# Half of the adaLN product on VectorE instead of TensorE, two chunks ahead

**Profiler page.** The page is one execution under the profiler, slowest core; times in us unless marked ns, Lnnn a source line. Parts: engine busy times, 40 slices in busy tenths (PEclk is TensorE's granted clock), DMA queues, the critical chain, the costliest instruction groups (busy, mean ns, idle before and its releaser), DMA issues.

```text
span 186.7 us, 2950 instructions; the slowest of 8 cores (184.0 to 186.7 us)
## 1 busy us (share of the span) xinstructions
PE 167.2 (90%) x1141; PEld 121.6 (65%) x1141; DVE 91.4 (49%) x179; ACT 70.9 (38%) x143; POOL 44.7 (24%) x39
## 2 busy tenths in 40 slices
PE   5929989999999999689689999999999699989980
PEld 5927755667766875223578988978777567766520
DVE  0182234634345401299981000677859788874303
ACT  2271142412333209951431203634691632444410
POOL 4000630333332207410740502231313330000001
PEclk9995599999999999999999999999999999999997
DMA  4999999999999952999992736603355035950001
GB/s 115 245 285 334 355 329 321 330 346 289 313 321 324 323 211 59 333 291 312 308 387 90 259 126 206 233 14 112 112 210 187 0 112 168 289 223 0 5 0 56
DMA packets 13566, 39.81 MB, mean 213 GB/s; under 512 B 2032, under 2 KB 2416, under 8 KB 13552
## 3 DMA queue, kind: packets, MB, share of 16 engines
q1 hardware_dynamic: 13408, 39.57, 65.1%
q10 hardware_dynamic: 144, 0.05, 0.1%
HBM read 39.35 MB, written 0.26 MB: 212 GB/s over the span
## 4 chain that ended last, share of the span: by engine, by line
PE 33%; DVE 22%; issue 22%; DMA 10%; ACT 9%; POOL 1%; SPq 0%; POOLq 0%; DVEq 0%; ACTq 0%
PE bank L772 8%; PE bank L774 7%; PE bank L773 7%; DMA raw<-in_w2nd 6%; DMA xT<-in_xT 4%; PE bank L799 4%; ACT t_swap L368 4%; DVE B L581 4%; DVE gacc L705 3%; DVE ssum L511 2%; PE bank L898 2%; DVE negm L721 2%; ACT w_hi L349 1%; PE bank L787 1%; ACT prob L464 1%
## 5 line engine op out<-in xcount | busy, mean ns | idle before, releaser
L314 POOL TENSOR_TENSOR w_lo<-raw,w_hi 128x768 fp32r<-128x768 f32 (+2 forms) x24 | 37.2, 1552 | 90.2 <-ACT w_hi L349 90.2
L772 PE MATMUL bank<-h_hi,w_hi 128*128 128x512 f32 x64 | 26.6, 416 | 1.3 <-DVE h_lo L548 1.3
L774 PE MATMUL bank<-h_hi,w_lo 128*128 128x512 f32 x64 | 25.2, 394 | 0.0
L773 PE MATMUL bank<-h_lo,w_hi 128*128 128x512 f32 x64 | 25.1, 391 | 0.0
L349 ACT ACTIVATE w_hi<-raw 128x768 fp32r<-128x768 f32 (+2 forms) x24 | 16.7, 697 | 17.9 <-DMA raw<-in_w2nd 12.1
L772 PE MATMUL bank<-w_hi,h_hi 128*128 128x264 f32 (+1 forms) x64 | 22.9, 358 | 0.0
L774 PE MATMUL bank<-w_hi,h_lo 128*128 128x264 f32 (+1 forms) x64 | 21.6, 337 | 0.0
L773 PE MATMUL bank<-w_lo,h_hi 128*128 128x264 f32 (+1 forms) x64 | 21.6, 337 | 0.0
L354 ACT ACTIVATE h_hi<-xT,shift 128x512 fp32r<-128x512 f32 x8 | 5.8, 722 | 31.9 <-DVE xT L543 27.3
L867 PE MATMUL bank<-raw,h_own 128*64 128x512 f32 x64 | 14.7, 598 | 2.8 <-ACT gates L378 2.5
L816 PE MATMUL bank<-q_bd 128*128 128x128 f32 x68 | 12.0, 349 | 5.4 <-DVE ssum L511 3.3
(11 more groups left out here) (175 smaller groups left out, 252.3 us busy)
## 6 DMA issues: line engine op xcount, KB each, us to landing
raw<-in_ada SPq DMA_DIRECT2D x16, 512.0 KB, 13.0
raw<-in_wq SPq DMA_DIRECT2D x8, 512.0 KB, 12.7
raw<-in_wz SPq DMA_DIRECT2D x8, 512.0 KB, 8.2
raw<-in_gate SPq DMA_DIRECT2D x8, 512.0 KB, 3.7
raw<-in_wo SPq DMA_DIRECT2D x8, 512.0 KB, 8.8
raw<-in_w SPq DMA_DIRECT2D x8, 384.0 KB, 12.2
raw<-in_w2nd SPq DMA_DIRECT2D x8, 260.0 KB, 10.5
raw<-in_fv SPq DMA_DIRECT2D x8, 256.0 KB, 4.5
```

Of the source, the lines that this page charges most:

```text
L314: pool.tensor_tensor(w_lo[:, s, 0:w], raw[:, UNIT[u] % NRAW, 0:w], w_hi[:, s, 0:w].bitcast(F32), ALU.subtract).then_inc(split_done, 1)
L772: pe.matmul(dst, l_hi, r_hi, start=start, stop=False)
L773: pe.matmul(dst, l_hi, r_lo, start=False, stop=False)
L774: return pe.matmul(dst, l_lo, r_hi, start=False, stop=stop)
```

**Old kernel.**

| what | before |
|---|---|
| runs, us | 188.42, 197.41, 187.23 (median 188.42) |
| the profiled execution, us | 188.45 |
| its span in the profile, us | 186.7 |
| TensorE busy | 167.2 us (90%), 1,141 matmuls |
| VectorE busy | 91.4 us (49%), 179 instructions |
| ScalarE busy | 70.9 us (38%) |
| GpSimd busy | 44.7 us (24%) |
| DMA | 39.81 MB, mean 213 GB/s |

**Computes.**

```python
# hybrid_layer, per layer
shift, scale, gate = jnp.split(jax.nn.silu(c) @ w_ada + b_ada, 3, axis=-1)
h = rms_norm(x, g_pre) * (1.0 + scale[:, None, :]) + shift[:, None, :]
proj = h @ w_in
...
(fq, fk, fv, ff, fz, nq, kc, vc, ks, vs, kw, vw, ng, nz) = jnp.split(proj, offsets, axis=-1)
...
o_fox = fox_attention(heads(fq, FOX_HEADS), heads(fk, FOX_HEADS), heads(fv, FOX_HEADS), log_f)
...
o_nsa = nsa_attention(q_n, kc_c, vc_c, ...)
...
y = jnp.concatenate([y_fox, y_nsa], axis=-1) @ w_out
return x + gate[:, None, :] * rms_norm(y, g_post)
```

**Modification.** Of each chunk's two units TensorE now takes only the first, in eight matmul records. VectorE takes the second (`ada_half`): one scaling and three multiply-adds over 256 columns, which leave 128 partial sums, one per partition, for each of the 256 columns in `ada_acc`. `ada_copy` adds `ada_acc` to the bank, the bank weighted by 1/32 since each band holds its sum in 32 equal rows, and the reduction behind the transposes goes over all 128 columns of each transpose instead of four. `ada_half` of chunk c+2 stands behind `ada_copy` of chunk c+1 in VectorE's order, and the slot of the second unit is released by VectorE instead of TensorE.

```diff
--- before.py
+++ after.py
@@ -169,6 +169,7 @@
             ssum = sb("ssum", [P, XW], F32, early)
             rstd = sb("rstd", [P, XW], F32, early)
             ada_sb = sb("ada_sb", [P, 2 * P], F32, early)
+            ada_acc = sb("ada_acc", [P, 2 * P], F32, early)
             ada_col = sb("ada_col", [P, 2], F32, early)
             var = sb("var", [P, NT + 1], F32, early)
             rstd_col = sb("rstd_col", [P, NT + 1], F32, early)
@@ -203,6 +204,7 @@
         sq_done, sq_added, var_ready, var_done, root_done, rstd_ready, rstd_done = (sem(n) for n in (
             "sq_done", "sq_added", "var_ready", "var_done", "root_done", "rstd_ready", "rstd_done"))
         tanhc_done, silc_done = sem("tanhc_done"), sem("silc_done")
+        ada_added = sem("ada_added")
         ada_ready, ada_copied, col_ready, xm_done, xo_done = (sem(n) for n in (
             "ada_ready", "ada_copied", "col_ready", "xm_done", "xo_done"))
         h_hi_done, own_done, h_cut = sem("h_hi_done"), sem("own_done"), sem("h_cut")
@@ -238,7 +240,7 @@
 
         released = {}
         for _k in range(KD):
-            released["ada", 2 * _k], released["ada", 2 * _k + 1] = (ada_ready, _k + 1), (ada_ready, _k + 1)
+            released["ada", 2 * _k], released["ada", 2 * _k + 1] = (ada_ready, _k + 1), (ada_added, 4 * _k + 4)
             released["wq", _k] = (q_used, _k + 1)
             released["gate", _k] = (gate_acc, _k + 1)
             released["wz", _k] = (z_used, _k + 1)
@@ -510,10 +512,29 @@
                     dve.wait_ge(sq_added, k - 1)
                 dve.tensor_tensor(ssum[:, :], ssum[:, :], sq[:, k % 2, :], ALU.add).then_inc(sq_added, 1)
 
+            def ada_half(c):
+
+                dve.wait_ge(silc_done, 1)
+                u = ("ada", 2 * c + 1)
+                dve.wait_ge(raw_landed[UNIT[u] % NRAW], landed(u))
+                if c:
+                    dve.wait_ge(ada_copied, c)
+                w = raw[:, UNIT[u] % NRAW, :]
+                for j in range(4):
+                    tile = w[:, 256 * j:256 * j + 256]
+                    if j == 0:
+                        dve.tensor_scalar(ada_acc[:, :], tile, silc[:, 0, 4:5], None, ALU.mult).then_inc(ada_added, 1)
+                    else:
+                        dve.wait_ge(ada_added, 4 * c + j)
+                        dve.scalar_tensor_tensor(ada_acc[:, :], tile, silc[:, 0, 4 + j:5 + j], ada_acc[:, :], ALU.mult, ALU.add)\
+                           .then_inc(ada_added, 1)
+
             def ada_copy(c):
 
                 dve.wait_ge(ada_ready, c + 1)
-                dve.tensor_copy(ada_sb[:, :], ADA_BANK[:, 0:2 * P]).then_inc(ada_copied, 1)
+                dve.wait_ge(ada_added, 4 * c + 4)
+                dve.scalar_tensor_tensor(ada_sb[:, :], ADA_BANK[:, 0:2 * P], 1.0 / 32, ada_acc[:, :], ALU.mult, ALU.add)\
+                   .then_inc(ada_copied, 1)
 
             dve.memset(var[:, NT:NT + 1], 1.0).then_inc(var_done, 1)
             dve.wait_ge(var_done, 1)
@@ -525,9 +546,7 @@
 
             def modulate(c):
                 dve.wait_ge(col_ready, c + 1)
-
-                link(dve.tensor_reduce(ada_col[:, :], MISC_BANK[:, 0:2 * P].rearrange("p (i j r) -> p i j r", i=2, j=4)[:, :, :, 0],
-                                       AX_X, ALU.add))
+                link(dve.tensor_reduce(ada_col[:, :], MISC_BANK[:, 0:2 * P].rearrange("p (i r) -> p i r", i=2), AX_X, ALU.add))
                 dve.tensor_scalar(shift[:, c:c + 1], ada_col[:, 0:1], vecT[:, V_BSHIFT + c:V_BSHIFT + c + 1], None,
                                   ALU.add)
                 link(dve.tensor_scalar(amul[:, c:c + 1], ada_col[:, 1:2], bscale1[:, c:c + 1],
@@ -548,12 +567,17 @@
                 dve.scalar_tensor_tensor(h_lo[:, c, :], xT[:, c, 0:SEQ], shift[:, c:c + 1], h_hi[:, c, :].bitcast(F32),
                                          ALU.add, ALU.subtract).then_inc(h_cut, 1)
 
+            ada_half(0)
             ada_copy(0)
             for c in range(KD):
                 modulate(c)
                 cut_h(c)
+                if c == 0:
+                    ada_half(1)
                 if c + 1 < KD:
                     ada_copy(c + 1)
+                if c + 2 < KD:
+                    ada_half(c + 2)
 
             def rope_cos(i):
                 dve.wait_ge(cs_in, 32)
@@ -792,12 +816,10 @@
                 pe.wait_ge(silc_done, 1)
                 if c:
                     pe.wait_ge(ada_copied, c)
-                for half in range(2):
-                    w = wait_raw(("ada", 2 * c + half))
-                    for j in range(4):
-                        k = 4 * half + j
-                        last = pe.matmul(ADA_BANK[32 * j:32 * j + 32, 0:2 * P], silc[:, 0, k:k + 1].to_broadcast([P, 32]),
-                                         w[:, 256 * j:256 * j + 256], start=(half == 0), stop=(half == 1))
+                w = wait_raw(("ada", 2 * c))
+                for j in range(4):
+                    last = pe.matmul(ADA_BANK[32 * j:32 * j + 32, 0:2 * P], silc[:, 0, j:j + 1].to_broadcast([P, 32]),
+                                     w[:, 256 * j:256 * j + 256], start=True, stop=True)
                 last.then_inc(ada_ready, 1)
 
             def columns(c):
```

**Predicted.** VectorE was to replace TensorE as the projection's limit, ending it about 1 us sooner; the chain after it waits for a w2nd load, expected 0.7 us sooner: 188.4 - 0.7 = 187.7 us, range 185.3 to 190.0.

**Effect.** New time over old: 1.0471, so slower.

The kernel takes 197.44 us (median of 4 runs) against 188.15 us before (median of 4): the ratio is 1.0471, 95% interval 1.0417 to 1.0525, that is about 8.9 us slower. The forecast of 187.7 us, 185.3 to 190.0, missed on the slow side.

The account below looks back on a forecast made before the run.

Parts of the forecast that it names:

- The idle time that the prediction filled: First projection: VectorE stands idle 2.24 us per 5.57 us chunk, waiting for TensorE's transposes.
- 1.7 us for the half: VectorE's four added 256-column operations per chunk: 0.25 us for the scaling plus 3 x 0.48 us.
- 5.28 us for the chunk: VectorE's series work per projection chunk: 3.33 us, plus 1.7 for the half and 0.25 for the longer reduction.
- its strongest way to the slower side: Multiply-adds stretch against GpSimd's subtractions: half 2.4 us, chunk 6.0 us, kernel about 192 us.
- slower by over 2%: Whole kernel: the slower outcome, given chance 0.08, against 0.83 for within 2% and 0.09 for faster.
- The reduction: VectorE's column reduction per projection chunk, over 256 columns in place of 8: 0.42 in place of 0.17 us.
- VectorE took over as the limit: In the projection VectorE replaces TensorE as the limit, so a chunk gains 0.3 us, not 0.5.
- the end of the projection on TensorE: Projection ends about 1 us sooner, but what follows waits for the second w2nd chunk's load, not TensorE.
- The 0.7 us gain: Load of the second w2nd chunk lands 0.7 us sooner, its slot coming free about 2 us sooner; the rest follows.
- TensorE's relief: Eight of sixteen adaLN matmuls per projection chunk removed: TensorE alone could go at about 5.07 us, from 5.57.

**Why the prediction was wrong.**

**The main cause.** The kernel lost 8.9 us because VectorE's half of the adaLN product runs into GpSimd's subtraction (w_lo, one per chunk), and one VectorE operation in seven of the eight halves stands still until the subtraction has ended. The scaling of 256 columns takes 0.35 us alone and 1.76 to 1.79 us in five of the eight halves (5 x 1.42 = 7.1 us); in the first two, a multiply-add took 2.05 and 2.15 us in place of 0.5 (3.2 us). Together that is 10.3 us, and the projection ends 10.5 us later (80.0 in place of 69.5). With GpSimd's subtractions of this stage cut to 16 of 768 columns it ended at 70.9 us, and the changed kernel took 189.75 us, 1.0003 of the kernel before (189.23 us in these runs), while the same cut in the kernel before changed nothing (189.51 us, 1.0003). With the subtraction whole but moved behind the half, the scaling fell to 0.35 us and the next operation with two SBUF inputs in its way rose from 0.82 to 1.79 us.

The Trainium skill, "SBUF — State Buffer", section "Who interferes with whom", says that VectorE and GpSimd share one pair of SBUF ports, that a VectorE operation in a two-port mode, or one with two SBUF inputs against a GpSimd instruction that reads SBUF, contends for it, and that whoever issues first has the pair for the whole instruction while the other one "fully blocks". The traces agree: the scaling ended 0.16 us behind a subtraction of 1.84 us, the three operations behind it, begun after the subtraction's end, kept their 0.5 us, and a reduction from PSUM wholly inside a subtraction kept its 0.42 us. In which mode the scaling ran, no trace shows.

**Why it happened in nearly every chunk.** ScalarE's h_hi releases both: VectorE goes on to h_lo (0.75 us), the copy and the half; ScalarE goes on to the next w_hi (0.83 us), which starts the subtraction. Both arrive about 0.2 us apart (the subtraction at 50.30, the scaling at 50.51), and each chunk brings them together again. Before the change nothing of VectorE's lay there: its idle 2.24 us held GpSimd's 1.84 us. The idle time that the prediction filled was idle on one engine but in use by another.

**The step that failed.** The prediction added up VectorE's work of a chunk from the lengths that its operations have alone, 1.7 us for the half and 5.28 us for the chunk, and put nothing into that sum for GpSimd's subtraction. The half took 3.26 us (50.51 to 53.77), the chunk 6.97. The prediction did name the meeting, as its strongest way to the slower side, at about 192 us, outside its range; all that is slower by over 2% had a chance of 0.08. It mis-sized it too: it took the mean of the kernel's later multiply-adds over 1,024 columns, 1.715 in place of 1.25 us, for a general stretch and scaled the half by it to 2.4 us. But that mean was made of four operations of 1.25 to 1.28 us and three of 2.30 or 2.31 us, which began inside later subtractions of GpSimd (the one at 130.11 us inside 129.88 to 131.35 us) and waited about 1 us each. What is added is a wait for the rest of GpSimd's instruction, whatever the VectorE operation's size. One wait per half was 1.42 us on a 1.84 us subtraction, and GpSimd's timeline beside VectorE's idle time would have shown that they meet.

**Two smaller steps.** VectorE's own work was 0.27 us more than summed: with the subtraction cut away a chunk took 5.55 us, not 5.28. The half took 1.84 us up to the reduction in place of 1.7 (the scaling 0.35 in place of 0.25, the multiply-adds 0.52 from one to the next in place of 0.48), and it began 0.13 us behind the copy's end. So even without GpSimd the chunk would have been as long as the 5.57 us of before. The reduction was right at 0.42 us.

**What was right.** VectorE took over as the limit. And the end of the projection on TensorE was not what the next stage waited for: with VectorE's half left out, TensorE finished the projection at 66.0 in place of 69.5 us, and the kernel took 189.91 us, 1.0027 of before. ScalarE waited 9.60 us for a load of w2nd. The 0.7 us gain that the prediction still allowed the load, for a slot that comes free 2 us sooner, did not come: issued 3.95 us sooner, the load was under way 15.78 in place of 11.27 us, and ScalarE began the chain at 71.86 us against 71.31 before. TensorE's relief had nothing to win.

**What was given back.** Of 10.5 us at the end of the projection, 8.0 are left at the end of the span; the stretch of the w2nd projection takes 28.7 in place of 31.3 us. Before, TensorE waited there twice for VectorE, 2.22 us in all:

```profile
92.51 0.63 PE L884 MATMUL bank<-kon,q_bd 128*128 128x128 f32 x4 [1.59 <-DVE q_bd L606]
...
96.62 0.63 PE L884 MATMUL bank<-kon,q_bd 128*128 128x128 f32 x4 [0.63 <-DVE sz L621]
```

After, TensorE was busy for all of the 28.70 us. It reached the stretch 10.6 us later (98.4 in place of 87.8 us), VectorE its q_bd only 4.4 us later (95.67 in place of 91.30), so that VectorE was done ahead of it. Part of the waits before came from the same kind of meeting: two VectorE operations ahead of q_bd and sz met GpSimd's later subtractions:

```profile
89.29 1.12 DVE L596 TENSOR_SCALAR gates<-gates 128x12 f32<-128x12 f32 x1
...
93.07 1.60 DVE L611 CAST selm_r<-selm_raw 128x640 fp32r<-128x640 f32 x1
```

After, those subtractions begin at 98.78 us, behind both, and the same operations take 0.17 and 0.49 us:

```profile
94.61 0.17 DVE L620 TENSOR_SCALAR gates<-gates 128x12 f32<-128x12 f32 x1
...
97.25 0.49 DVE L635 CAST selm_r<-selm_raw 128x640 fp32r<-128x640 f32 x1
```

This is read from the two traces; no run tested it.

**What to carry to other kernels.**

Before work is put into an engine's idle time, look at what the other engines do in that time: idle time of VectorE under a GpSimd elementwise operation was not free here for operations that read and write SBUF over many columns (12 were enough), and the price was a wait for the rest of GpSimd's instruction, however short the VectorE operation. A group whose mean lies far above its minimum should be opened before it is scaled: a few long waits and a general stretch give the same mean and quite different sums. And ask first what relief of the busiest engine is worth: here half of TensorE's product could be left out altogether for no gain, since a load ended last.

**What the runs showed of the hardware that was not expected.**

A VectorE operation of 12 columns, 0.17 us alone, took 1.12 us against GpSimd's subtractions, and one of 256 columns 1.79 in place of 0.35 us, while one-column operations (0.21 us) and reductions from PSUM (0.42 us) inside a subtraction took no longer. The wait followed what was left of GpSimd's instruction, less 0.14 to 0.2 us, and not the size of the VectorE operation. The scaling at 50.51 us had 1.63 us of subtraction ahead of it and took 1.44 us longer; with the subtraction behind the half, the product xT at 50.26 us had 1.17 us ahead and took 0.97 us longer; the 12 columns, at 89.29 us of the kernel before, had 1.09 us ahead and took 0.95 us longer.

GpSimd's subtraction of 768 columns stayed at 1.80 to 1.84 us in every chunk, met or not: there the wait fell on VectorE alone, even where a multiply-add is recorded 0.03 us ahead of the subtraction (27.69 against 27.72 us). But it can fall on GpSimd. In the kernel before, a subtraction of 520 columns that began at 88.28 us, 0.05 us behind a VectorE product with two SBUF inputs (88.23 to 89.26 us), took 2.10 us where its like took 1.29 to 1.32. That is a reading of one trace, and no run tested it.

TensorE's granted clock fell with the new gaps. After 2.25 us without work it was 0.50, the lower level of 1.2 GHz, from 36.2 to 38.9 us, and the matmul that starts that chunk took 0.76 in place of 0.47 us:

```profile
36.20:38.90 2.70, 2.65 (x7) 2.14 (x8) 2.49 (x4) 0.09 (x1) 1.82 (x1) 0.50 1.03 283
38.90:80.00 41.10, 34.48 (x172) 23.40 (x170) 30.17 (x54) 13.68 (x25) 12.53 (x8) 1.00 0.71 230
```

After the later gaps of about 1.6 us it stayed at 1.00. Here it cost nothing, since VectorE, at work on its half until 39.81 us, was the limit of that chunk.
